# Fox query projection moved into the steps of the banded attention, and six of eight adaLN blocks moved into the Fox steps

## What was changed

The four 256-column blocks of Fox keys and queries in the input projection become two (keys alone). The Fox queries are made as twelve groups (4 blocks of 128 columns by 3 chunks, 24 matmuls each, in PSUM bank 7): group 0 ahead of the banded loop, and group w+1 in step w between the scores and the transposes. Their weights come by four DMAs and are split in the banded steps too. To make room, the banded keys of both heads share one buffer (the second head's are split after the eighth scores), the products of every step use bank 6 alone and are three matmuls of 512 columns per key block in place of six of 256, and the first head's outputs are kept in the query buffer and split later in two large operations. Of the eight adaLN blocks, two stay at steps 13 and 15 of the banded loop, and six go into the Fox pairs, two in each of the first three. The diff, cut to its core (unchanged waits with renamed semaphores and the moved buffers are left out):

```diff
-N_FM, N_TM, N_WO, N_MLP = 4, 5, 4, 4
+NADA = 1 + NB2
+N_FM, N_TM, N_WO, N_MLP = 2, 5, 4, 4
 W_WO0 = N_FM + N_TM
 W_MLP0 = W_WO0 + N_WO
 NW = W_MLP0 + N_MLP * MSTEPS
-FM_COLS = [C_KF, C_KF + 256, C_QF, C_QF + 256]
+FM_COLS = [C_KF, C_KF + 256]
+NQF = 12
 ...
+        qraw = [at(f"qraw{t}", [P, KT, P], F32, o + 25728 + t * TOK * 4) for t in range(4)]
+        wql = at("wql", [P, KT, P], F32R, dz + 12288)
+        mrow = at("mrow", [P, P], F32, dz + 16384)
 ...
+                at(f"sk1{l}", [P, SEQ], F32R, hb), at(f"sk2{l}", [P, SEQ], F32R, hb + 4096),
+                [at(f"sq1{l}{i}", [P, 4, P], F32R, lb + i * 2048) for i in range(2)],
+                at(f"svh{l}", [P, TT, 2, HD], F32R, la), at(f"svl{l}", [P, TT, 2, HD], F32R, la + 4096),
 ...
         PJ = [("f", b, j, c) for c in range(NCH) for b in range(2) for j in range(2)] + \
-             [("f", b, j, c) for b in range(2, N_FM) for j in range(2) for c in range(NCH)] + \
 ...
+                    if n == 4:
+
+                        sp.wait_ge(sm("h_ok"), l * 6 + 3)
+                        for t in range(4):
+                            c1 = C_QF + t * P
+                            sp.dma_start(qraw[t][:, :, :], a["w_in"][l1, :, c1:c1 + P].rearrange("l (k p) n -> p (l k) n", p=P)).then_inc(sm("qraw_in"), 16)
 ...
-                for b in range(2, 16):
-                    if b == 10:
-                        wait_apart(sp, ("const_in", 64), ("f_kept", (l + 1) * 16), ("fz_ok", 5 * l + 2))
-                        load_rows(0, 0)
-                    sp.wait_ge(sm("ada_mm"), NB1 + l * NB2 + b // 2)
-                    load_ada(b)
-                wait_apart(sp, ("const_in", 64), ("fz_ok", 5 * (l + 1)))
+                def load_adas(m):
+                    for hf in range(2):
+                        src = a["w_ada"][l, hf * 512:(hf + 1) * 512, bass.ds((m + NB1) * 512, 512)].rearrange("(k p) n -> p k n", p=P)
+                        sp.dma_start(ada_v[hf][:, :].rearrange("p (k n) -> p k n", k=KT // 2), src).then_inc(sm(f"ada_v_in{hf}"), 16)
+                wait_apart(sp, ("cb_ok", 1), ("qf_mm", (l + 1) * NQF))
+                load_adas(0)
+                wait_apart(sp, ("const_in", 80), ("f_kept", (l + 1) * 16), ("fz_ok", 5 * l + 2))
+                load_rows(0, 0)
+                sp.wait_ge(sm("ada_mm"), NB1 + l * NB2 + 1)
+                load_adas(1)
+                sp.wait_ge(sm("ada_mm"), NB1 + l * NB2 + 2)
+                load_adas(2)
+                wait_apart(sp, ("const_in", 80), ("fz_ok", 5 * (l + 1)))
                 load_rows(0, 1)
-                with sp.Fori(1, 4) as t:
-                    for h in range(2):
-                        sp.wait_ge(sm("fs_mm"), (l * 4 + t) * 16 - 8 + 8 * h)
-                        load_rows(t, h)
+                def fox_loads(t, last):
+                    sp.wait_ge(sm("ada_mm"), NB1 + l * NB2 + 3 + 2 * t)
+                    load_adas(3 + 2 * t)
+                    sp.wait_ge(sm("fs_mm"), (l * 4 + t) * 16 + 8)
+                    load_rows(t + 1, 0)
+                    if not last:
+                        sp.wait_ge(sm("ada_mm"), NB1 + l * NB2 + 4 + 2 * t)
+                        load_adas(4 + 2 * t)
+                    sp.wait_ge(sm("fs_mm"), (l * 4 + t) * 16 + 16)
+                    load_rows(t + 1, 1)
+                with sp.Fori(0, 2) as t:
+                    fox_loads(t, False)
+                fox_loads(2, True)
 ...
-                pool.wait_ge(sm("s_mm"), l * 16 + 8)
-                pool.wait_ge(sm("sq_lo"), l * 16 + 8)
+                pool.wait_ge(sm("og_lo"), 2 * (l + 1))
+                pool.wait_ge(sm("qf_ev"), (l + 1) * NQF)
 ...
+                    if g == 1:
+                        act.wait_ge(sm("s_mm"), l * 16 + 8)
+                    copy(sk1[0:64, :], ks[r, 0:SEQ]).then_inc(sm("sk_hi"), 1)
+                    copy(sk1[64:128, :], ks[r, 0:SEQ]).then_inc(sm("sk_hi"), 1)
+
+                def qw_hi(t):
+
+                    act.wait_ge(sm("qraw_in"), (l + 1) * 64)
+                    if t >= 2:
+                        act.wait_ge(sm("qf_mm"), l * NQF + 3 * (t - 1))
+                    copy(wqh[t % 2][:, :, :], qraw[t][:, :, :]).then_inc(sm("qw_hi"), 1)
+
+                def q_evac(gi):
+
+                    t, c = gi // 3, gi % 3
+                    act.wait_ge(sm("qf_mm"), l * NQF + gi + 1)
+                    copy(qf[:, t, c * CH:(c + 1) * CH], ps[:, 7, 0:CH], scale=SCALE).then_inc(sm("qf_ev"), 1)
 ...
                 def o_hi(w):
                     g, i = w // 8, w % 8
                     act.wait_ge(sm("so_mm"), l * 16 + w + 1)
-                    if w % 2:
-                        copy(mrow[:, (w // 2) * P:(w // 2 + 1) * P], ps[:, 7, 256:256 + P])
-                    copy(hh[:, 2 * g:2 * g + 2, i * P:(i + 1) * P],
-                         ps[:, 6 + w % 2, 0:256].rearrange("p (t n) -> p t n", t=2)).then_inc(sm("so_hi"), 1)
+                    if g:
+                        act.wait_ge(sm("qf_mm"), (l + 1) * NQF)
+                    for d in range(2):
+                        r = slice(64 * d, 64 * d + 64)
+                        copy((hh if g else qs)[r, 2 * g:2 * g + 2, i * P:(i + 1) * P],
+                             ps[r, 6, 256 * d:256 * d + 256].rearrange("p (t n) -> p t n", t=2)).then_inc(sm("so_hi"), 1)
+                def og_hi(t):
+                    act.wait_ge(sm("so_hi"), l * 32 + 16)
+                    act.wait_ge(sm("qf_mm"), (l + 1) * NQF)
+                    copy(hh[:, t, 0:SEQ], qs[:, t, 0:SEQ]).then_inc(sm("og_hi"), 1)
+                def m_row(m, bank, c0):
+                    act.wait_ge(sm("ada_mm"), NB1 + l * NB2 + m + 1)
+                    act.wait_ge(sm("mod_mm"), 1 + l * NB2 + m)
+                    copy(mrow[:, :], ps[:, bank, c0:c0 + P]).then_inc(sm("mrow_ok"), 1)
 ...
                     if 0 <= w + 1 < 16:
                         expo(w + 1)
+                    if 0 <= w - 2 < 16:
+                        o_hi(w - 2)
                     if w in (15, 16):
                         act.wait_ge(sm("st_mm"), l * 16 + w)
                         fox_expo(0, w - 15, True)
+                    if w in (14, 16):
+                        m_row((w - 14) // 2, 7, 256)
                     if 0 <= w < 16:
                         pt_hi(w)
-                    if 0 <= w - 2 < 16:
-                        o_hi(w - 2)
                     if 2 <= w + 3 < 16:
                         q_hi(w + 3)
                     if w == -1:
                         v_hi(0)
+                    if w + 1 < NQF:
+                        q_evac(w + 1)
                     if w == 0:
-                        for i in range(3):
-                            act.wait_ge(sm(f"ko_out{i}"), (l + 1) * 48)
-                    if w == 1:
+                        act.wait_ge(sm("ko_out0"), (l + 1) * 80)
+                        act.wait_ge(sm("ko_out1"), (l + 1) * 64)
+                    if w in (0, 3, 6):
+                        qw_hi(w // 3 + 1)
+                    if w == 5:
                         k_hi(1)
                     if w == 8:
                         v_hi(1)
-                    if w == 9:
-                        act.wait_ge(sm("s_mm"), l * 16 + 8)
+                    if w == 11:
+                        og_hi(0)
+                        og_hi(1)
+                        act.wait_ge(sm("qf_ev"), (l + 1) * NQF)
                         stack_hi(0, 0, 0, True)
 ...
+                def qw_lo(t):
+                    dve.wait_ge(sm("qw_hi"), l * 4 + t + 1)
+                    if t:
+                        dve.wait_ge(sm("qf_mm"), l * NQF + 3 * t)
+                    dve.tensor_tensor(wql[:, :, :], qraw[t][:, :, :], wqh[t % 2][:, :, :].bitcast(F32), ALU.subtract).then_inc(sm("qw_lo"), 1)
 ...
                 def o_lo(w):
-                    g, i = w // 8, w % 8
-                    dve.wait_ge(sm("so_hi"), l * 16 + w + 1)
-                    dve.tensor_tensor(hl[:, 2 * g:2 * g + 2, i * P:(i + 1) * P], ps[:, 6 + w % 2, 0:256].rearrange("p (t n) -> p t n", t=2),
-                                      hh[:, 2 * g:2 * g + 2, i * P:(i + 1) * P].bitcast(F32), ALU.subtract).then_inc(sm("so_lo"), 1)
+                    i = w - 8
+                    for d in range(2):
+                        r = slice(64 * d, 64 * d + 64)
+                        dve.wait_ge(sm("so_hi"), l * 32 + 2 * w + 2)
+                        ins = dve.tensor_tensor(hl[r, 2:4, i * P:(i + 1) * P], ps[r, 6, 256 * d:256 * d + 256].rearrange("p (t n) -> p t n", t=2),
+                                                hh[r, 2:4, i * P:(i + 1) * P].bitcast(F32), ALU.subtract)
+                    ins.then_inc(sm("so_lo"), 1)
+                def og_lo(t):
+                    dve.wait_ge(sm("og_hi"), 2 * l + t + 1)
+                    dve.tensor_tensor(hl[:, t, 0:SEQ], qs[:, t, 0:SEQ], hh[:, t, 0:SEQ].bitcast(F32), ALU.subtract).then_inc(sm("og_lo"), 1)
+                def mod_block(m, bank, c0):
+                    dve.wait_ge(sm("mod_mm"), 2 + l * NB2 + m)
```

(146 more changed lines are left out.)

83 lines of the change are left out of this document (32 added, 51 removed).

## The computation

```python
mod = jnp.dot(jax.nn.silu(c), w_ada) + b_ada              # adaLN: 6 x 1024 per layer
sh1, sc1, gt1, sh2, sc2, gt2 = jnp.split(mod[:, None, :], 6, axis=-1)
h = rms_norm(x, g_pre_mix) * (1 + sc1) + sh1
z = jnp.dot(h, w_in)
q_s, k_s, v_s, q_f, k_f, v_f, fg = jnp.split(z, SPLITS, axis=-1)
# group A: banded attention, 8 query heads on 2 key heads of 64, each row sees up to 192 keys, sinks
# group B: Fox attention, 8 heads of 64, causal, bias F_q - F_k with F the running sum of log f
o = jnp.concatenate([swa(q_s, k_s, v_s, sinks), fox(q_f, k_f, v_f, logf)], axis=-1)
x = x + gt1 * rms_norm(jnp.dot(o, w_out), g_post_mix)
x = x + gt2 * rms_norm(jnp.square(relu(jnp.dot(h2, w_up))) @ w_down, g_post_mlp)
```

## Where the time went without the edit

| what | value |
|---|---|
| median of 3 runs | 3033.64 us (3030.35 to 3040.51) |
| the profiled execution's span | 3033.5 us |
| TensorE busy | 2869.4 us (95%) |
| VectorE busy | 1323.9 us (44%) |
| ScalarE busy | 963.9 us (32%) |
| GpSimd busy | 134.6 us (4%) |
| moved by DMA | 203.30 MB, mean 67 GB/s |

### Profiler output for the unedited kernel

One profiled execution on the slowest core, in us unless ns is written; L12 is line 12 of the kernel. 1 busy time (PEld: TensorE's weight loads), 2 busy tenths in 40 slices (PEclk: granted clock), 3 DMA queues, 4 the chain that ended last, 5 costly groups with the idle time before them and its releaser, 6 DMA issues. The chain is left out here.

```text
span 3033.5 us, 47824 instructions
## 1 busy us (share of the span) xinstructions
PE 2869.4 (95%) x19473; PEld 2704.7 (89%) x19489; DVE 1323.9 (44%) x2393; ACT 963.9 (32%) x1948; POOL 134.6 (4%) x108
## 2 busy tenths in 40 slices
PE   6999888899999999999999998888999999999997
PEld 5999667789999999999989976677989999999997
DVE  3114667734633333333461356677174333333335
ACT  4222446634321112211241234566152222111222
POOL 0000001101000000000010000111010000000000
PEclk8999789999999999999999987899999999999998
DMA  8110330032211111111211113201221111111121
GB/s 292 43 58 29 107 122 2 18 113 80 89 42 63 62 55 55 41 65 60 111 67 57 46 58 112 85 2 56 102 86 42 56 42 41 46 51 41 41 81 63
DMA packets 135343, 203.30 MB, mean 67 GB/s; under 512 B 8352, under 2 KB 90320, under 8 KB 134672
## 3 DMA queue, kind: packets, MB, share of 16 engines
q1 hardware_dynamic: 135200, 201.27, 19.3%
HBM read 170.45 MB, written 31.00 MB: 66 GB/s over the span
## 5 line engine op out<-in xcount | busy, mean ns | idle before, releaser
L1590 PE MATMUL ps<-hh,wh 128*128 128x352 f32 x2304 | 756.0, 328 | 15.1 <-DVE wl L1107 11.0
L1592 PE MATMUL ps<-hh,wl 128*128 128x352 f32 x2304 | 743.9, 323 | 0.0
L1591 PE MATMUL ps<-hl,wh 128*128 128x352 f32 x2304 | 742.6, 322 | 0.0
L1590 PE MATMUL ps<-uh,wh 128*128 128x352 f32 x1536 | 500.2, 326 | 4.1 <-DVE modn L1542 2.6
L1591 PE MATMUL ps<-ul,wh 128*128 128x352 f32 x1536 | 493.0, 321 | 0.0
L1592 PE MATMUL ps<-uh,wl 128*128 128x352 f32 x1536 | 493.0, 321 | 0.0
L1590 PEld LDWEIGHTS ps<-hh,wh 128*128 128x128 f32 x2304 | 435.6, 189 | 21.3 <-DVE wl L1107 11.0
L1591 PEld LDWEIGHTS ps<-hl,wh 128*128 128x128 f32 x2304 | 436.5, 189 | 1.3
L1592 PEld LDWEIGHTS ps<-hh,wl 128*128 128x128 f32 x2304 | 435.5, 189 | 0.0
L620 ACT ACTIVATE wh<-raw 128x2048 fp32r<-128x2048 f32 (+1 forms) x90 | 172.0, 1911 | 579.7 <-PE ps L1978 578.9
L1107 DVE TENSOR_TENSOR wl<-raw,wh 128x2048 fp32r<-128x2048 f32 (+1 forms) x90 | 207.6, 2306 | 310.4 <-ACT wh L620 310.4
(11 more groups left out here) (265 smaller groups left out, 3854.2 us busy)
## 6 DMA issues: line engine op xcount, KB each, us to landing
ada_v<-w_ada SPq DMA_DIRECT2D x32, 1024.0 KB, 7.4
raw<-w_up SPq DMA_DIRECT2D x32, 1024.0 KB, 5.1
raw<-w_down SPq DMA_DIRECT2D x32, 1024.0 KB, 5.0
raw<-w_in SPq DMA_DIRECT2D x16, 1024.0 KB, 5.1
x_kept<-xr SPq DMA_DIRECT2D x6, 1408.0 KB, 9.9
xf<-x_kept SPq DMA_DIRECT2D x2, 4224.0 KB, 12.7
x_kept<-xf SPq DMA_DIRECT2D x6, 1408.0 KB, 5.7
xr<-x_kept SPq DMA_DIRECT2D x2, 4224.0 KB, 13.1
```

Source lines behind the costliest of these rows:

```text
L1590: pe.matmul(out, w_hi, m_hi, start=start and k == 0, stop=False)
L1591: pe.matmul(out, w_hi, m_lo, start=False, stop=False)
L1592: return pe.matmul(out, w_lo, m_hi, start=False, stop=stop and k == nk - 1)
```

## Measured

About level: a run takes 0.3% more time than it did.

The kernel became slightly slower: 3044.82 us, median of 13 runs (3039.59 to 3048.16), against 3034.78 us of 13 runs before (3029.58 to 3043.21). The ratio is 1.003, 95% interval 1.0022 to 1.0039. The forecast was 2970 us.

What follows compares the result with a forecast made beforehand. TensorE was taken to bound the kernel before and after the change. Per layer -46 + 4 + 12 = -30 us, over two layers -60 and a little more if the clock recovers fully, gave 2970 us, between 2925 and 3012.

Steps and rivals of the forecast that it cites:

- 46 us out of the projection: Input projection: taking twelve groups of 24 matmuls out, 288 x 0.159 us, removes 46 us per layer outright.
- 4 into the banded steps: Banded steps, per layer: -21 for blocks leaving, +46 for groups, -16 for filled waits, some -5 for clock; about 132 to 136 us.
- 12 into the Fox steps: Fox steps: six adaLN blocks at 3 us cost 18 us, a third taken as filling idle time, +12 us per layer.
- about eleven waits of 1.5 us are filled (-16): Banded steps: Fox query groups fill about eleven TensorE waits of 1.5 us, -16 us per layer.
- The wait of 1.48 us ahead of the scores: Banded steps: 1.48 us of a 9.79 us step with an adaLN block is waiting for VectorE's split of the queries.
- Taking out six blocks: Banded steps: six adaLN blocks, 3.5 us each, leave, -21 us per layer.
- The shared key buffer: Banded steps: sharing the key buffer may cost a wait of 2 us where the second head begins.
- The clock did rise, as forecast: Banded steps: the clock, held up by the dense groups, gives back some 5 us per layer.
- The way to the other side that the forecast named: Banded and Fox steps: VectorE/ScalarE chain paces; 46 us return, blocks cost 18, buffers 5, less 21; about 3038 us, no separate chance.

## Afterwards

### Why the prediction was wrong

The forecast was 2970 us, between 2925 and 3012; 3044.8 was measured, 10 us more than before. Per layer it took 46 us out of the projection, put 4 into the banded steps and 12 into the Fox steps. In the two layers the projection became 46.5 and 38.7 us shorter, the banded steps grew by 25.6 and 27.6, the Fox steps by 22.0 and 20.9.

**The main cause: the Fox query groups filled none of the idle time of the banded steps, because they stand on the wrong side of the wait.** TensorE waits at the end of a banded step, after the products and ahead of the next scores. That wait ends a chain that starts at the transposes: ScalarE copies the transposed probabilities (1.03 us), then makes the high part of the next queries (0.84), VectorE makes the low part (0.86), and the scores start. A group placed ahead of the transposes delays the start of this chain by its own 3.93 us and covers nothing of it: the wait was 10.1 us in the first layer's stage, and TensorE's idle time there 30.7 us, 26.7 before. With seven eighths of the groups' matmuls left out the banded stages fell by 35.0 and 37.7 us, nearly their whole length. With the groups unmoved but the high part of the queries put ahead of the copy in ScalarE's list, the step fell from 10.03 to 8.94 us, the stages from 187.0 and 188.7 to 170.2 and 170.5, and the kernel to 3008.2 us, 0.9911 of the kernel before. With that list unmoved and the groups put behind the transposes, the step was 8.92 us and the kernel took 3019.6 us. Either edit alone turns the slowdown of 10 us into a gain.

The ScalarE edit is what the Trainium skill advises in "Perfetto Trace Analysis", section "Optimization Strategy": find the gaps on the engine that matters, find the instruction that updates the semaphore it waits on, and make that dependency start sooner. The runs agree, 3044.8 to 3008.2 us. The Trainium skill's "PSUM — Partial Sum Buffer", section "Engine vs sequencer instructions", calls the queue of ScalarE a strict FIFO. The trace agrees: the high part starts only behind the copy, for which ScalarE had stood idle 5.07 us, though its inputs were ready: with the two calls swapped it ran ahead of the copy.

**The step that failed: "about eleven waits of 1.5 us are filled (-16)".** It priced the groups in the banded steps at 46 us less 16, because the steps had idle time, without asking which instruction ends that idle time. None of it was filled, and putting only the high part of the queries ahead of the copy gave 16.8 and 18.2 us per layer, about half of it as a higher clock. The wait of 1.48 us ahead of the scores, read in the trace before, was also counted to the step that holds an adaLN block. It stands ahead of the scores that follow a step without one. The trace before said where the hole was and what covered it: behind a step with a block, which stood between transposes and products, the scores started without idle time; behind a step without, they waited. So the old blocks already filled every second hole, from a place behind the start of the chain. The change took six of the eight away and put the new work in front of the transposes; the wait then came in ten steps (10.1 us) where it had come in eight (14.8).

**The other terms of the banded stage.** Taking out six blocks was priced at 3.5 us each, 21 in all; from one start to the next those of layer 0 took 18.0 us. They ran for the most part at the lower clock (a median of 421 ns per matmul against 273 after). By the waits of the neighbouring steps each had also covered a hole of about 1.5 us, which opened when the block left; no run takes the blocks out alone. The shared key buffer was priced at 2 us. Where the second head begins the scores waited 5.5 us in layer 0, and 4.6 with the high part of the queries ahead of the copy. The split of the new keys has to wait for the last scores of the first head, but these had ended by 324.8 us, and the split began 7 us later: it too stands behind the copy in ScalarE's list. The changed kernel:

```profile
324.39 0.38 PE L1798 MATMUL ps<-sk,sq 64*128 64x256 f32 x1
...
329.70 1.03 ACT L640 ACTIVATE spth<-ps 128x1024 fp32r<-128x1024 f32 x1 [5.06 <-PE ps L1878]
331.85 2.12 ACT L640 ACTIVATE sk<-ks 64x1024 fp32r<-64x1024 f32 x2
334.00 2.46 DVE L1279 TENSOR_TENSOR sk<-ks,sk 64x1024 fp32r<-64x1024 f32 x2 [2.08 <-ACT sk L640]
336.56 0.37 PE L1792 MATMUL ps<-cb 128*128 128x128 bf16 x2 [5.51 <-issue]
```

No run moves this split, so what it would give back is not shown.

The clock did rise, as forecast, from 0.78 to 0.88. With the queries' high part moved ahead the banded stages grew by 8.8 and 9.4 us over before, not far from the +4 of the sum. By the forecast's own figures a step without a block, less its wait and with a group, comes to 6.75 - 1.48 + 3.82 = 9.1 us; without the wait 8.94 was measured. So the price of the group was right, and the condition, that the wait goes, was not met there.

**The Fox steps were mis-sized: +12 forecast, +22.0 and +20.9 measured.** The forecast priced six blocks at 3 us each and had a third of that fill idle time; a block took 1.88 us. With seven eighths of their matmuls left out the stages fell by 11.6 and 10.9 us, more than the 9.9 us of those matmuls, and TensorE's idle time stayed at 23.4 us, so they filled none. The rest of the growth, about 9 us per layer, was not in the sum at all: each block now brings its own row copy, small matmul and add, and the Fox scores wait for the add six times (3.7 us, the same with the blocks cut short). Over the kernel before idle time grew by 2.3 us; how the rest, more busy time, divides between clock and small matmuls stays open.

**What was right.** The projection became 46.5 us shorter in layer 0, 46 forecast. In layer 1 it was 38.7. Of the 7.8 us between them 3.3 lie in the stretch from the output projection into the MLP, which took 183.7 us, before 180.4, at a clock of 0.96 against 0.98, although TensorE was busy nearly all the time; the others lie behind 1404 us, in the end of the MLP and the next projection, and were not followed. The way to the other side that the forecast named, all of the groups' time coming back because they lengthen a chain through ScalarE and VectorE, and the blocks at full price, was the true one in its mechanism, and it was given far too small a chance. That its 3038 us come near the 3044.8 is partly luck: it priced a block in the Fox steps at 3 us, which took 1.88, and put nothing for the 9 us that came beside it.

### What to carry to other kernels

A share of idle time says that an engine has room, not where. Before moving work into a loop, find the instruction ahead of which the engine idles and follow the chain back to the instruction that starts it: here filler between those two covered the whole hole, and filler ahead of the starting instruction was paid nearly in full. Where an in-order engine stands at a late input with ready work behind it in its list, reorder that list first; here two swapped calls were worth 36.6 us (3044.8 to 3008.2).

### What was unexpected

The adaLN blocks had run for the most part at the lower of the two clocks in the kernel before, in steps that TensorE was busy through for 43 of 50 us. The durations of their matmuls (min/median/max in ns), before:

```profile
L1631 PE MATMUL ps<-ada_v,scp x1024: 269/421/423, 336.8 to 1935.3; 128*32 128x128 f32 x171
```

and after:

```profile
L1719 PE MATMUL ps<-ada_v,scp x1024: 269/273/297, 417.2 to 2074.7; 128*32 128x128 f32 x171
```

The shortest ones are alike; the median fell from 421 to 273 ns. From its start to the next instruction's a block took 2.7 to 3.6 us before, but for one of the eight in each layer that took 1.9, and 1.88 after. A price read in a stage at the low clock is too high for the same work in a stage at the higher one.
